# Low parts of the weights: DMAs that add the weights onto their negated high parts, in place of GpSimd subtractions

**Profile.** One profiled execution on the slowest core, in us unless ns is written; L12 is line 12 of the kernel. 1 busy time (PEld: TensorE's weight loads), 2 busy tenths in 40 slices (PEclk: granted clock), 3 DMA queues, 4 the chain that ended last, 5 costly groups with the idle time before them and its releaser, 6 DMA issues.

```text
span 2297.1 us, 28810 instructions
## 1 busy us (share of the span) xinstructions
PE 1819.5 (79%) x7858; PEld 1142.3 (50%) x7858; DVE 1644.1 (72%) x3217; ACT 1050.2 (46%) x2457; POOL 1046.5 (46%) x702
## 2 busy tenths in 40 slices
PE   5857999657888888787976679985687887887778
PEld 5745888533443344342465568975343442443324
DVE  5899357568777777867759974565778778777785
ACT  6543644425444454444463455433344444444343
POOL 2542767234444344443453437660444444444442
PEclk9778999879999999999987889987899999999999
DMA  5231445269999999999922214450999999999997
GB/s 188 94 99 55 147 131 178 77 255 421 421 422 422 422 422 422 422 422 419 387 85 83 92 65 150 146 172 28 390 421 422 422 422 422 422 422 422 421 389 273
DMA packets 104314, 660.14 MB, mean 287 GB/s; under 512 B 11536, under 2 KB 11536, under 8 KB 36240
## 3 DMA queue, kind: packets, MB, share of 16 engines
q0 software_dynamic: 73728, 536.90, 56.4%
q1 hardware_dynamic: 30480, 121.95, 15.6%
HBM read 656.71 MB, written 2.10 MB: 287 GB/s over the span
## 4 chain that ended last, share of the span: by engine, by line
PE 32%; DMA 20%; DVE 17%; issue 15%; POOL 6%; ACT 4%; DVEq 3%; ACTq 1%; POOLq 1%; SPq 0%
DMA arena<-in_table,idx 20%; PE psum L523 15%; POOL w_lo L354 5%; PE psum L390 5%; PE psum L391 5%; PE psum L392 5%; DVE psum L1289 4%; POOL arena L335 1%; ACTq L1028 1%; ACT gates L1041 1%; DVEq L1292 1%; ACT L1036 1%; PE psum L402 1%; DVE arena L1573 1%; DVE b_hi L1123 1%
## 5 line engine op out<-in xcount | busy, mean ns | idle before, releaser
L523 PE MATMUL psum<-arena,gates 128*128 128x512 f32 x2048 | 1004.2, 639 | 264.9 <-ACT gates L1041 264.4
L335 POOL DMA_INDIRECT arena<-in_table,idx x512 | 590.8, 1154 | 842.4 <-PE psum L523 644.3
L1289 DVE CUSTOM_DVE_ANT_0 psum<-arena,xn 128x1024 f32<-128x1024 f32 x512 | 631.5, 1233 | 275.6 <-DMA arena<-in_table,idx 239.4
L523 PEld LDWEIGHTS psum<-arena,gates 128*128 128x128 f32 x2048 | 390.8, 201 | 844.1 <-ACT gates L1041 465.2
L354 POOL TENSOR_TENSOR w_lo<-ring,w_hi 128x1024 fp32r<-128x1024 f32 x168 | 444.8, 2668 | 366.4 <-ACT w_hi L855 365.4
L1036 ACT ACTIVATE small<-small 128x1 f32<-128x1 f32 x512 | 102.8, 201 | 552.5 <-DVE small L1289 552.0
L390 PE MATMUL psum<-h_hi,w_hi 128*128 128x256 f32 x1104 | 336.5, 305 | 17.8 <-POOL w_lo L354 12.5
L391 PE MATMUL psum<-h_lo,w_hi 128*128 128x256 f32 x1104 | 320.3, 290 | 0.0
L392 PE MATMUL psum<-h_hi,w_lo 128*128 128x256 f32 x1104 | 319.7, 290 | 0.0
L855 ACT ACTIVATE w_hi<-ring 128x1024 fp32r<-128x1024 f32 x168 | 175.2, 1062 | 193.1 <-PE psum L392 182.5
L390 PEld LDWEIGHTS psum<-h_hi,w_hi 128*128 128x128 f32 x1104 | 220.2, 200 | 34.1 <-POOL w_lo L354 13.9
(11 more groups left out here) (296 smaller groups left out, 2214.0 us busy)
## 6 DMA issues: line engine op xcount, KB each, us to landing
ring<-in_units SPq DMA_DIRECT2D x180, 512.0 KB, 3.4
zs<-in_wq SPq DMA_DIRECT2D x16, 1024.0 KB, 8.9
arena<-in_table,idx POOLq DMA_INDIRECT x512, 12.6
par<-in_par SPq DMA_DIRECT2D x3, 799.0 KB, 8.4
zs<-memT_scratch SPq DMA_DIRECT2D x2, 1024.0 KB, 9.0
arena<-in_mem SPq DMA_DIRECT2D x1, 1024.0 KB, 6.8
x<-in_x SPq DMA_DIRECT2D x1, 1024.0 KB, 8.9
memT_scratch<-arena SPq DMA_DIRECT2D x1, 1024.0 KB, 4.8
```

The costliest lines, as they stand in the source:

```text
L335: pool.indirect_dma_start(out=rows[:, k % SLOTS, :], out_offset=None, in_=table_d, in_offset=bass.IndirectOffsetOnAxis(ap=idx[:, tt, k:k + ...
L523: m = nc.tensor.matmul(M[2 * tt + half][:, :], diag[:, k % 4, :], rows[:, k % SLOTS, D + half * HALF:D + (half + 1) * HALF], start=(first ...
L1289: V.tensor_tensor_reduce(out=junk, in0=rows[:, s, 0:D], in1=xn[:, tt, :], scale=1.0, scalar=0.0, op0=ALU.mult, op1=ALU.add, accum_out=act_ ...
```

**Old kernel.**

- time, median of 3: 2296.53 us (2295.76 to 2297.96)
- profiled execution, its own time: 2298.88 us
- its span in the trace: 2297.1 us
- TensorE matmul busy: 1819.5 us (79%)
- VectorE busy: 1644.1 us (72%)
- ScalarE busy: 1050.2 us (46%)
- GpSimd busy: 1046.5 us (46%)
- DMA moved: 660.14 MB, mean 287 GB/s
- mean granted TensorE clock: 0.904 of full speed

**Reference program.**

```python
for i in range(DEPTH):                       # DEPTH = 2
    hn = rmsnorm(x, norm_mix[i])
    proj = hn @ w_in[i]
    q, k, v, s5_u, ssd_z, ssd_xbc, ssd_dt, gates = _split_in_proj(proj)
    branch_a = sliding_window_attention(q, k, v, attn_sinks[i]) @ w_attn_out[i]
    ys5 = jax.nn.gelu(s5_mixer(s5_u, ...))
    branch_b = (ys5 @ s5_glu_a[i]) * jax.nn.sigmoid(ys5 @ s5_glu_b[i])
    branch_c = ssd_mixer(ssd_z, ssd_xbc, ssd_dt, ...) @ w_ssd_out[i]
    g = jax.nn.sigmoid(gates.reshape(b, l, N_BRANCH, D_MODEL))
    merged = g[:, :, 0] * branch_a + g[:, :, 1] * branch_b + g[:, :, 2] * branch_c
    x = x + merged @ w_o[i]
    x = x + memory_cross_attention(rmsnorm(x, norm_xattn[i]), rmsnorm(mem, norm_mem[i]), ...)
    x = x + peer_ffn(rmsnorm(x, norm_ffn[i]), ...)   # per token and head: 16 of 16384 rows u, v gathered
return rmsnorm(x, norm_final)
```

**Patch.** ScalarE makes the high part as before, and then also writes the negated unit (`scale=-1.0`), rounded to fp32r, into `w_lo`, and signals `hi_ready`. GpSimd then issues a DMA that adds the unit, read from HBM a second time, onto `w_lo`. TensorE waits for that transfer (`lo_in`, one semaphore for each ring buffer) in place of `lo_ready`, and the sync engine reloads a ring buffer after ScalarE's copies. The first four units of a layer are treated in the same way: their transfers are issued among the gathers of the last head, and the VectorE subtractions are gone.

```diff
--- before.py
+++ after.py
@@ -226,7 +226,8 @@
         xT_full, hi_made, hT_ready = sig("xT_full", 16, 4), sig("hi_made", 16, 4), sig("hT_ready", 16, 4)
 
         tile_done = sig("tile_done", 7)
-        hi_ready, lo_ready, unit_used = sig("hi_ready", UNITS), sig("lo_ready", UNITS), sig("unit_used", UNITS)
+        hi_ready, unit_used = sig("hi_ready", UNITS), sig("unit_used", UNITS)
+        lo_in = [sig(f"lo_in{r}", 16 * UNITS // RING) for r in range(RING)]
         proj_free = [sig("proj_free0", (JOBS + 1) // 2), sig("proj_free1", JOBS // 2)]
 
         score_full = sig("score_full", 6)
@@ -290,7 +291,7 @@
             with sp.Fori(0, depth) as L:
                 for n in range(UNITS):
 
-                    sp.wait_ge(lo_ready.sem, lo_ready.at(L, n + 1))
+                    sp.wait_ge(hi_ready.sem, hi_ready.at(L, n + 1))
                     sp.dma_start(ring[:, n % RING, :], units_d[L * UNITS + (n + RING)]).then_inc(
                         unit_in[n % RING].sem, 16)
                     if n == U_SSD:
@@ -322,7 +323,7 @@
         def _(pool):
 
 
-            def gathers(L, h, first):
+            def gathers(L, h, first, last=False):
                 for tt in range(TT):
 
                     pool.wait_ge(idx_ready.sem, idx_ready.at(L, h * TT + (tt + 1)))
@@ -336,6 +337,9 @@
                             out=rows[:, k % SLOTS, :], out_offset=None, in_=table_d,
                             in_offset=bass.IndirectOffsetOnAxis(ap=idx[:, tt, k:k + 1], axis=0),
                         ).then_inc(row_in[k % SLOTS].sem, 16)
+                        if last and tt == 0 and k >= TOPK - RING:
+                            n = k - (TOPK - RING)
+                            weight_lo(hi_ready.at(L, UNITS + n + 1), n, units_d[L * UNITS + (UNITS + n)])
 
             def into_tiles(dst, src, scale):
 
@@ -346,13 +350,20 @@
                         src.rearrange("p (j i) -> p j i", i=16)[64 * g:64 * g + 64, :, :], scale, 0.0, ALU.mult, ALU.add)
                 return last
 
+            def weight_lo(need, r, unit):
+
+                pool.wait_ge(hi_ready.sem, need)
+                nc.gpsimd.sem_inc(gather_go.sem, 1)
+                pool.dma_start(w_lo[:, r, :], unit.bitcast(F32R), accum_op=ALU.add).then_inc(lo_in[r].sem, 16)
+
+            for n in range(RING):
+                weight_lo(n + 1, n, units_d[n])
+
             with pool.Fori(0, depth) as L:
                 def weights_lo(n0, n1):
 
                     for n in range(n0, n1):
-                        pool.wait_ge(hi_ready.sem, hi_ready.at(L, n + 1))
-                        nc.gpsimd.tensor_tensor(w_lo[:, n % RING, :], ring[:, n % RING, :],
-                                                w_hi[:, n % RING, :].bitcast(F32), ALU.subtract).then_inc(lo_ready.sem, 1)
+                        weight_lo(hi_ready.at(L, n + 1), n % RING, units_d[L * UNITS + n])
 
 
                 weights_lo(4, 6)
@@ -375,8 +386,9 @@
                 pool.drain()
                 weights_lo(10, UNITS)
                 gathers(L, 0, True)
-                with pool.Fori(1, PH) as h:
+                with pool.Fori(1, PH - 1) as h:
                     gathers(L, h, False)
+                gathers(L, PH - 1, False, last=True)
 
 
         @block.tensor
@@ -408,7 +420,7 @@
 
             def unit(n):
 
-                pe.wait_ge(lo_ready.sem, at(lo_ready, n + 1))
+                pe.wait_ge(lo_in[n % RING].sem, at(lo_in[n % RING], 16 * (n // RING + 1)))
                 return w_hi[:, n % RING, :], w_lo[:, n % RING, :]
 
             def job(j):
@@ -822,7 +834,8 @@
             def memory_hi(n, at):
 
                 act.wait_ge(unit_in[n].sem, at(unit_in[n], 16))
-                A(w_hi[:, n, :], ring[:, n, :], ACT.Copy).then_inc(hi_ready.sem, 1)
+                A(w_hi[:, n, :], ring[:, n, :], ACT.Copy)
+                A(w_lo[:, n, :], ring[:, n, :], ACT.Copy, scale=-1.0).then_inc(hi_ready.sem, 1)
 
             def memory_out(j, at):
 
@@ -852,7 +865,8 @@
                         act.wait_ge(unit_in[n % RING].sem, unit_in[n % RING].at(L, 16 * (n // RING + 1)))
                         if n >= RING:
                             act.wait_ge(unit_used.sem, unit_used.at(L, n - RING + 1))
-                        A(w_hi[:, n % RING, :], ring[:, n % RING, :], ACT.Copy).then_inc(hi_ready.sem, 1)
+                        A(w_hi[:, n % RING, :], ring[:, n % RING, :], ACT.Copy)
+                        A(w_lo[:, n % RING, :], ring[:, n % RING, :], ACT.Copy, scale=-1.0).then_inc(hi_ready.sem, 1)
                         made[0] = n + 1
 
                 def evac(j, out, func=ACT.Copy, **kw):
@@ -1161,11 +1175,6 @@
                 STT(out, e_p, 1.0, e_i[:, :].bitcast(F32), ALU.add, ALU.mult)
                 dve.drain()
 
-            def memory_lo(n, at):
-
-                dve.wait_ge(hi_ready.sem, at(hi_ready, n + 1))
-                TTn(w_lo[:, n, :], ring[:, n, :], w_hi[:, n, :].bitcast(F32), ALU.subtract).then_inc(lo_ready.sem, 1)
-
             def s5_small():
 
                 exp_exact(dts5, pr("ldt"))
@@ -1188,8 +1197,6 @@
             norm_T(lambda k: k, pr("g_mem"), hi=b_hi, lo=b_lo)
             dve.drain()
             V.tensor_copy(eid[:, 3:4], layer_base).then_inc(hm_ready.sem, 1)
-            for n in range(RING):
-                memory_lo(n, lambda s, k: s.at(0, k))
             s5_small()
             dve.wait_ge(const_in.sem, 16)
             dve.wait_ge(x_in.sem, 16)
@@ -1309,9 +1316,6 @@
 
                             dve.wait_ge(par_in.sem, par_in.at(L, 32))
                             s5_small()
-                        if not more and n in range(5, 9):
-                            memory_lo(n - 5, lambda s, i: s.at(L, s.per + i))
-
                         if not more and n == 9:
                             dve.wait_ge(memT_in.sem, memT_in.at(L, 16))
                             TTn(memT, memT, bc(pr("g_mem"), 2, [P, KT, SEQ]), ALU.mult)
```

**Estimate beforehand.** The prediction took VectorE to pace the 60 to 260 us stretch and DMA engines to be full in the gathers. Terms over two layers: -48 + 10 (copies) + 4 (transfers) + 14 (gathers) = -20 us, 2276 us, range 2242 to 2325.

**Outcome.** Slower: a run takes 2.7% more time than it did.

| | before | after |
|---|---|---|
| time, median | 2296.67 us | 2357.47 us (2352.74 to 2365.66) |
| ratio to before | | 1.0268, 95% interval 1.0239 to 1.0297 |
| span of the profiled execution | 2297.1 us | 2356.4 us |
| VectorE busy | 1644.1 us | 1461.8 us |
| ScalarE busy | 1050.2 us | 1219.2 us |

The account below looks back on a forecast made before the run.

Parts of the forecast that it names:

- The adding transfer lands in 6 us, hidden by the ring of four, +2 us per layer: Projections: the transfer replacing each 2668 ns GpSimd subtraction takes 6 us with addition and issue, hidden by four buffers; +2 us per layer.
- the halving: Gathers: the addition perhaps halves the DMA rate, doubling the 5 us that four transfers (2 MB at 417 GB/s) take per layer.
- The subtractions slow VectorE: 60 to 260 us stretch: GpSimd's subtractions seem to slow VectorE; a two-input 128x1024 operation averages 2300 ns, 1226 elsewhere.
- -48 us for no longer slowing it: Projections, two layers: VectorE freed of 168 GpSimd subtractions; per layer 18 us in the VectorE-paced stretch, 6 in the second half.
- The subtraction's own 2.7 us: VectorE-paced stretch: the subtractions' own length is worth little, as TensorE waited for them only 6.6 us in a layer.
- The copies, +5 us per layer: 60 to 260 us stretch: added ScalarE copies of 1062 ns per unit, some 40 us, delay its evacuations; +5 us per layer.
- The gathers, +7 us per layer: Gathers: four adding transfers per layer, 5 us, perhaps double, less four VectorE subtractions that bound nothing; +7 us per layer.
- An adding transfer of 15 us or more, 2360 us: Strongest way to slower (0.29): with such transfers TensorE waits for most units and the gathers stall too; 2360 us.

**Why the prediction was wrong.**

**Forecast and result.** The forecast was 2276 us, 20 us faster, with 2242 to 2325 as the range; measured were 2357.5 us, 61 us slower.

**The main cause.** A DMA that adds occupies the DMA engines 1.8 times as long as one that copies, 2.75 against 1.52 us of all 16 engines for 512 KB, and together with the load of the same unit it fills them where TensorE uses units fastest. Units then came every 3.8 us. With only the additions turned into plain copies the kernel took 2242 us, 115 us less than with them, and with the competing loads cut to 4 KB it took 2263. Both are faster than the kernel before. When the starts of the same matmuls with and without additions are compared, 35 us of the 115 lie in the later half of each layer's projections, 70 in both. TensorE's wait for units was 160.3 us with additions and 70.0 with copies, and its busy time for the same matmuls 1852.3 and 1808.6 us, at a mean granted clock of 0.905 and 0.918. So part of the loss is clock: at 405 to 409 us, just after a wait of 2 us, the granted clock was 0.58 and the matmuls started 0.21 us apart, against 0.12 us at 1.00 in the 8 us before that wait. How far the waits bring this about was not tested.

**The ledger.** Three measured steps lead from 2297 to 2357 us. With GpSimd's subtractions cut to 16 columns the kernel before took 2178 us: -120. With plain second transfers and the negating copies it took 2242: +64, of which the copies by themselves, added to the kernel before, cost 18; the rest (a landing of 5.6 us where a subtraction had been, the traffic) was not split. With the addition: +115.

**"The adding transfer lands in 6 us, hidden by the ring of four, +2 us per layer."** This step failed. It landed in 9.3 us (median), and TensorE waited 160 us for it, in 84 waits. The chain that ended last, in a stretch of the kernel after (start us, us, what), shows the loop of one ring buffer:

```profile
413.31 1.06 ACT w_lo L869
414.57 0.47 issue
415.06 9.09 DMA w_lo<-in_units
424.20 0.50 PE psum L402
...
428.22 1.05 ACT w_lo L869
429.47 0.47 issue
429.96 9.42 DMA w_lo<-in_units
439.42 0.50 PE psum L402
```

From landing to landing 15.2 us pass, for four buffers: 3.8 us a unit. The transfer is 9.4 of them. The prediction had no figure for how often TensorE wants a unit, so "hidden" rested on nothing. With the loads cut, units followed each other every 2.9 us, and TensorE was busy 39.95 of 40 us.

**What the rows before already said.** In the later half of the projections (260 to 460 us before) one plain transfer per unit, with little else, kept the DMA engines busy for 0.41 of the time, at 132 GB/s. A second one makes 0.82. The prediction itself thought that an addition might halve the rate; applied here that gives 0.41 + 0.82 = 1.23, more than there is. It applied the halving only to the gathers, where the DMA engines were full already, and not to the projections, of which it only noted that they were not full. Measured in the kernel after: 0.94 over 117 us of the first layer's later projections, and 1.05 in 40 us of them.

**"The subtractions slow VectorE."** Right, and confirmed: cutting them to 16 columns took 169 us off VectorE's busy time and 120 us off the time, and a subtraction of 904 columns that nothing uses, put behind each 16-column one, brought back 126 and 79 us of these. The durations of one VectorE operation, the scan of L1435 (a running sum over 256 columns), in the kernel before (minimum, median and maximum ns) show how it works:

```profile
L1435 DVE TENSOR_TENSOR_SCAN arena<-small,arena x64: 655/664/2873, 78.1 to 1316.9; 128x256 f32<-128x256 f32 x64
```

After:

```profile
L1439 DVE TENSOR_TENSOR_SCAN arena<-small,arena x64: 664/667/694, 95.9 to 1327.7; 128x256 f32<-128x256 f32 x64
```

In the kernel before, 44 of the 64 scans ran in 655 to 694 ns and the other 20 in 2727 to 2873, with none between: these took 2.1 to 2.2 us more, somewhat less than a GpSimd subtraction lasted (2.34 us at least). They were held up as a whole, not slowed. The Trainium skill, SBUF — State Buffer, section "SBUF: two separate sides", has a rule for it: a VectorE operation with two SBUF inputs and a GpSimd operation that reads SBUF lock each other out for a whole instruction. The trace agrees, with its two separate groups of durations.

**"-48 us for no longer slowing it."** The term was mis-sized: with the subtractions cut to 16 columns it measured -120. The scans were overlooked, 64 of them with 0.66 us each on average, 42 us of VectorE time. Per layer, 18 us were counted up to the end of the stretch that VectorE paces, where that run shows 43, and 6 in the rest of the projections, where it shows 18. The subtraction's own 2.7 us was called worth little because TensorE waited only 12.5 us for it in all; about 40 us hung on the earlier `w_lo` and the smaller load together, and which of the two it was is open.

**"The copies, +5 us per layer."** Added alone to the kernel before, ScalarE's negating copies cost 18 us for both layers, so 9 per layer: the term was too small. That they delay ScalarE's other work fits: VectorE's wait for ScalarE's `arena` at L1336 grew from 19.9 to 29.4 us.

**"The gathers, +7 us per layer."** From the first gathers of layer 1 to its last, the lag of TensorE's matmuls behind the kernel before grew by 6.0 us with adding transfers (28.5 to 34.5) and not at all with plain ones, and by some 4 us in layer 2: the size was about right, and it is the addition's.

**"An adding transfer of 15 us or more, 2360 us."** The way to the other side was named with nearly the measured time, but its condition was wrong: 9.3 us were enough, TensorE waited for about half of the units (84 waits), and the gathers did not stall.

**What stays open.** At the start of the two layers 24 and 21 us were lost against the kernel before, with the competing loads cut to 4 KB 22.5 and 10, and with plain copies 10 in each. So the addition has a part in it in both layers, and the competing load in the second. GpSimd's drains have none in the end: without them the kernel took 2363.75 us. What the other 10 us are made of is not known; 4 of them also appear with ScalarE's copies alone.

**What to carry to other kernels.**

Moving work to the DMA engines costs engine time by stage: multiply the share of the stage in which it lands (here 0.41 for one transfer a unit) by what is added, with the addition at 1.8 times a copy, before calling it hidden, and set the landing time against the period in which the ring's buffers go round. GpSimd operations with SBUF inputs can cost more by what they do to VectorE than by their own length: look for a VectorE group whose maximum is several times its median. To size that gain, cut the suspected operation to a few columns; that one run showed 120 us to be had, of which this change gave all and more away.

**What the runs showed of the hardware.**

An adding DMA of 512 KB from HBM into SBUF took 2.75 us of all 16 engines, a plain one 1.52, and the stage with both kinds was full at 278 GB/s where plain ones moved 346 at a share of 0.99 and the gathers 417 at 1.01. With hardly any load beside it the adding one took 2.92 us, so its price isn't due to the mixture; a plain one alone on GpSimd's queue was not measured. The Trainium skill, Collectives: The Full Stack, section "The bandwidth ceiling: the fold count and why AG ≠ RS ≠ AR", puts the cost of the reducing transfers of a collective on their second source read and not on the arithmetic, with a measured ratio of 1.93. This case's 1.8 is near it, but no run here tells the read from the arithmetic.

A GpSimd drain behind an adding DMA that GpSimd had just issued lasted until that DMA had landed, in both layers: issued at 72.3 and 1225.8 us, landed at 82.7 and 1234.7, the next operation at 82.97 and 1235.0. With the drains taken out, that operation started at 73.3 us in layer 1.
